# Mixer of a hybrid decoder layer, from whole-sequence phases to causal blocks of 512 tokens with paced table casts

## The diff under test

The first four stages become one. It goes over the sequence in four blocks of 512 tokens; a block has 20 slots (the first 16), and each slot holds one attention unit. A table places the other work of the mixer in the slots: the projections, convolution, gates and scan of the block that comes next, the group norms of this block, and the output projection, residual and second norm of the block before. Twenty-two slots ahead hold the first block's preparation, 14 at the end the last block's output. An attention unit now has 512 columns for each of two heads (76 units in place of 192); the bias is added in PSUM in place, the exponential reads PSUM, and the value products and denominators of all three dilations of a head pair and block add up in two PSUM banks, so that the adds on VectorE into accumulators go. The values are projected once; the rows are stored to DRAM and read back in the order of dilations 4 and 16. In dilation 16 a unit is made of 16 pieces of 32 queries. The input weights are cast once, stored as bfloat16 and read again for each later block. The square roots and sigmoids of the mixer become Ln, Exp and Tanh. The normalised rows for the expert layer go through DRAM. Of the 64 table casts 38 are issued one for every second attention unit, and 26 in the choice of the first block's experts.

```diff
+    CAST_M = 38
+
+    def slots(b):
+        return {-1: range(-2, 20), 0: range(16), 4: range(14)}.get(b, range(20))
+
+    def slot_of(b, base):
+        return base * 4 // 5 if b == 0 and base >= 0 else base
+
+    NEXT_BLOCK = {
+        -2: ("square1 0",),
+        -1: ("square1 1", "scale1 0"),
+        0: ("turn1 0", "square1 2", "scale1 1"),
+        1: ("turn1 1", "square1 3", "scale1 2"),
+        2: ("turn1 2", "scale1 3"),
+        3: ("turn1 3",),
+        4: ("x_chunk 0", "x_chunk 1"),
+        5: ("gate_chunk 0", "gate_chunk 1", "conv 0"),
+        6: ("values 0", "conv 1"),
+        7: ("values 1",),
+        8: ("lru_gates 0", "values 2", "lru_decay 0"),
+        9: ("values 3", "x_chunk 2", "lru_beta 0", "x_chunk 3"),
+        10: ("lru_scan 0", "conv 2"),
+        11: ("gate_chunk 2", "conv 3", "gate_chunk 3"),
+        12: ("keys 0",),
+        13: ("lru_gates 1", "keys 1", "lru_decay 1"),
+        14: ("keys 2", "lru_beta 1"),
+        15: ("keys 3", "lru_scan 1"),
+        17: ("queries 0",),
+        18: ("queries 1", "queries 2"),
+        19: ("queries 3",),
+    }
+    THIS_BLOCK = {
+        1: ("group_square 0", "group_sum 0", "group_rstd 0"),
+        2: ("group_scale 0",),
+    }
+    LAST_BLOCK = {
+        0: ("group_square 1", "group_sum 1", "group_rstd 1"),
+        1: ("group_scale 1",),
+        3: ("out 0", "out 1"),
+        4: ("out 2", "square2 0"),
+        5: ("out 3", "scale2 0"),
+        6: ("out 4", "turn2 0", "square2 1"),
+        7: ("out 5", "scale2 1"),
+        8: ("out 6", "turn2 1", "square2 2"),
+        9: ("out 7", "scale2 2"),
+        10: ("turn2 2", "square2 3"),
+        11: ("scale2 3",),
+        12: ("turn2 3",),
+    }
+
+    def side(b, s):
+
+        for table, t in ((LAST_BLOCK, b - 1), (THIS_BLOCK, b), (NEXT_BLOCK, b + 1)):
+            if 0 <= t < 4:
+                for base in table:
+                    if (base >= 0 or b < 0) and slot_of(b, base) == s:
+                        for name in table[base]:
+                            kind, j = name.split()
+                            yield t, kind, int(j)
+        if b + 2 < 4 and s - slots(b)[-1] - 1 in NEXT_BLOCK:
+            for name in NEXT_BLOCK[s - slots(b)[-1] - 1]:
+                kind, j = name.split()
+                yield b + 2, kind, int(j)
+
+    SHARED = {"turn1": 1, "x_chunk": 1, "gate_chunk": 1, "values": 1, "keys": 1, "queries": 1, "lru_gates": 4,
+              "group_sum": 1, "out": 1, "turn2": 1}
+    shared_bank = {}
+    count = 0
+    for b in range(-1, 5):
+        for s in slots(b):
+            for t, kind, j in side(b, s):
+                shared_bank[t, kind, j] = count
+                count += SHARED.get(kind, 0)
+
+    def x_bank(t, kind, j, part=0):
+        return 6 + (shared_bank[t, kind, j] + part) % 2
+
...
+    UNITS = [(b, c, kind) for b in range(4) for c in range(4)
+             for kind in (("n0", "n1", "m0", "f") if b == 0 else ("n0", "n1", "m0", "m1", "f"))]
+
...
+    def segments(b, kind):
+
+        t0 = 512 * b
+        if kind == "n0":
+            yield (t0, 1, 128), (0, 1, 256), 128
+            if b > 0:
+                yield (t0 - 128, 1, 128), (0, 1, 128), 0
+            yield (t0 + 128, 1, 128), (128, 1, 128), 384
+        elif kind == "n1":
+            yield (t0 + 256, 1, 128), (256, 1, 256), 128
+            yield (t0 + 128, 1, 128), (256, 1, 128), 0
+            yield (t0 + 384, 1, 128), (384, 1, 128), 384
+        elif kind == "f":
+            for r in range(16):
+                yield (r, 16, 32 * (b + 1)), (r, 16, 32), 32 * r
+        elif b == 0:
+            for r in range(4):
+                yield (r, 4, 128), (r, 4, 128), 128 * r
+        else:
+            for r in range(2 * int(kind[1]), 2 * int(kind[1]) + 2):
+                yield (t0 - 512 + r, 4, 128), (r, 4, 128), 256 * (r % 2)
+                yield (t0 + r, 4, 128), (r, 4, 128), 256 * (r % 2) + 128
...
+                        e.dma_start(out=v_d[i * 128:(i + 1) * 128, :], in_=V1[:, i % NV1, :]).then_inc(s_vst[i % 2], 16)
+                        if j == 3:
+                            for m in range(2):
+                                e.wait_ge(s_vst[m], 32 * (t + 1))
+                            rows = v_d[512 * t:512 * t + 512, :]
+                            e.dma_start(out=V4[:, t % 3, :, :].rearrange("p r c -> p (r c)"),
+                                        in_=rows.rearrange("(p r) c -> p (r c)", r=4)).then_inc(s_V4, 16)
+                            e.dma_start(out=V16[32 * t:32 * t + 32, :, :].rearrange("p r c -> p (r c)"),
+                                        in_=rows.rearrange("(p r) c -> p (r c)", r=16)).then_inc(s_V16, 16)
+                    if t == 0 and kind in ("x_chunk", "values", "keys", "queries") and j == 1:
+                        store_w({"x_chunk": 0, "values": 1, "keys": 3, "queries": 4}[kind])
+                    if t == 0 and kind == "x_chunk" and j == 3:
+                        store_w(2)
+                    if t < 3 and kind == "keys" and j == 3:
+                        load_w(5 * t + 5)
+                    if t < 3 and kind == "queries" and j == 3:
+                        load_w(5 * t + 6)
+                    if t >= 1 and kind == "gate_chunk" and j == 1:
...
+        def load_u2(b):
+            if b >= 3:
+                e.wait_ge(s_hps, 4 * NU * (b - 2))
+            e.dma_start(out=ub[b % 3][:], in_=u2_d[b]).then_inc(s_ub[b % 3], 16)
...
 
     def pool_program(e):
-        def load_chunk(q):
-            if 3 <= q < 11:
-                e.wait_ge(s_lps, 16 * ((q - 3) // 2) + 4 * ((q - 3) % 2) + 4)
-            elif q >= 11:
-                e.wait_ge(s_pps, 20 * ((q - 11) // 3) + (4, 8, 20)[(q - 11) % 3])
-            col = chunk_cols[q]
-            e.dma_start(out=wsl[q % 3][:], in_=w_in_src[:, :, col:col + 128]).then_inc(s_wsl[q % 3], 16)
-
-
-        def cast_tables(n0, n1):
-            for n in range(n0, n1):
-                dst, src = ((ub_d, peer_ut_d), (vb_d, peer_v_d))[n % 2]
-                a = 4 * (n // 2)
-                e.dma_start(out=dst[a:a + 4].rearrange("i p x -> (i p) x"),
-                            in_=src[a:a + 4].rearrange("i p x -> (i p) x")).then_inc(s_tab, 16)
-
+        def cast_table(n):
+            dst, src = ((ub_d, peer_ut_d), (vb_d, peer_v_d))[n % 2]
+            a = 4 * (n // 2)
+            e.dma_start(out=dst[a:a + 4].rearrange("i p x -> (i p) x"),
+                        in_=src[a:a + 4].rearrange("i p x -> (i p) x")).then_inc(s_tab, 16)
+
...
+        load_first_w(0)
         e.memset(ones_f[:], 1.0).then_inc(s_ones, 1)
         e.memset(ones_b[:], 1.0).then_inc(s_ones, 1)
-        phase_end(e, 1)
+        e.memset(hist[:], 0.0).then_inc(s_ones, 1)
+        e.memset(carry[:], 0.0).then_inc(s_ones, 1)
+        load_first_w(1)
         e.dma_start(out=wrg[:], in_=wrg_d).then_inc(s_wgl, 16)
         e.dma_start(out=wig[:], in_=wig_d).then_inc(s_wgl, 16)
-        for q in range(8):
-            load_chunk(q)
-            cast_tables(3 * q, 3 * q + 3)
-        phase_end(e, 2)
-        for c in range(4):
-            for q in range(8 + 3 * c, 11 + 3 * c):
-                load_chunk(q)
-                cast_tables(3 * q, 3 * q + 3)
-            e.memset(y3[:, c, :], 0.0).then_inc(s_mz, 1)
-            if c > 0:
-                e.wait_ge(s_yatt, c)
-            e.memset(dacc[:], 0.0).then_inc(s_mz, 1)
-        phase_end(e, 3)
-        cast_tables(60, 64)
+        for q in range(2, 5):
+            load_first_w(q)
         e.dma_start(out=wo[:], in_=w_out_d.rearrange("(k p) c -> p k c", p=128)).then_inc(s_wo, 16)
-        phase_end(e, 4)
+        for n in range(CAST_M):
+            e.wait_ge(s_S, 2 * n + 1)
+            cast_table(n)
+        phase_end(e, 1)
 
         def load_wq(m):
             if m >= NWQ:
...
-        load_v(1)
-        for z in range(NUT):
-            load_u(z)
         for g in range(FIRST, LAST):
+            if CAST_M < 64 and g < -14 and g % 2 == 0:
+                n = CAST_M + (g - FIRST) // 2
+                if n < 64:
+                    cast_table(n)
+            if g == -4:
+                for n in range(CAST_M + 26, 64):
+                    cast_table(n)
+                e.wait_ge(s_tab, 16 * 64)
+                load_v(0)
+                load_v(1)
+                for z in range(NUT):
+                    load_u(z)
             if g >= 0 and g + NUT < 16 * NU:
                 load_u(g + NUT)
             if g >= 8 and g % 4 == 0 and g // 4 < 4 * NU:
...
+        def values_tile(t, j):
+            bk = x_bank(t, "values", j)
+            qq = 5 * t + 1
+            wait_w(e, qq)
+            e.wait_ge(s_uT, 4 * t + 4)
+            take(bk, s_V1, 4 * t + j + 1)
+            for k in range(8):
+                ins = e.matmul(bank(bk), lhsT=uT[:, k, j * 128:(j + 1) * 128],
+                               rhs=wr[:, 4 * (qq % 2):4 * (qq % 2) + 4, k, :], start=(k == 0), stop=(k == 7))
+            ins.then_inc(s_pv, 1)
+
+        def lru_gates(t, p):
```

(221 more changed lines are left out.)

817 lines of the change are left out of this document (405 added, 412 removed).

## What the kernel has to compute

```python
D_MODEL, BATCH, SEQ = 1024, 8, 2048            # float32 throughout
DILATED_GROUPS = ((128, 1), (512, 4), (2048, 16))   # (window, dilation), 8 heads of 64
def hybrid_mixer(u, ...):
    z = u @ w_in                                # 1024 -> 2560: x | gate | q | k | v, 512 each
    xc = causal_depthwise_conv(x_lru, conv_w, conv_b)            # width 4
    # rg_lru: r, i = sigmoid of block-diagonal products (blocks of 64);
    # a = exp(-8 r softplus(-lam)); h_t = a h_{t-1} + sqrt(1 - a^2) i x
    y_lru = rg_lru(xc, ...) * gelu(gate)
    # per dilation d and residue class: band of 128 keys back (stride d), + T5 bias;
    # the three outputs are merged by their softmax denominators
    y_att = dilated_attention(q / 8, k, v, rel_bias)
    return concat([rmsnorm(y_lru), rmsnorm(y_att)]) @ w_out
h = x + hybrid_mixer(rmsnorm(x), ...)
h = h + peer_ffn(rmsnorm(h), ...)     # top 16 of 128x128 experts per head, 16384 experts, 8 heads
h = h + sigmoid(rmsnorm(h) @ w_ple_gate) * (p @ w_ple_proj)
out = rmsnorm(h)
```

## Where the time went without the edit

| what | before |
|---|---|
| median of 3 runs | 3973.34 us (3972.73 to 3976.46) |
| the profiled execution's own time | 3969.92 us |
| its span on the slowest core (cores: 3931.3 to 3968.3) | 3968.3 us |
| TensorE matmul busy | 2850.4 us (72%) |
| VectorE busy | 2303.1 us (58%) |
| ScalarE busy | 1120.2 us (28%) |
| table cast of 1 MB written, x64, issue to landing | 54.3 us and 52.8 us |

### Its profile

How to read it: one execution, slowest core, us unless ns; L and a number is a source line. 1 busy time by engine, 2 the same in 40 slices (tenths; PEclk the granted TensorE clock), 3 DMA queues, 4 the chain that set the end, 5 groups by cost and what they waited for, 6 DMA issues and landing times.

```text
span 3968.3 us, 48963 instructions; the slowest of 8 cores (3931.3 to 3968.3 us)
## 1 busy us (share of the span) xinstructions
PE 2850.4 (72%) x15600; PEld 1434.1 (36%) x15600; DVE 2303.1 (58%) x5127; ACT 1120.2 (28%) x1666; POOL 374.4 (9%) x503
## 2 busy tenths in 40 slices
PE   2322477672344239989899988999888999999555
PEld 1111244441122225444445444445444444444222
DVE  3243266665238996788846888846887742222234
ACT  4323133331121233223322233322133321111155
POOL 1000010000001001101011100011101111111000
PEclk9666676676787558999999999999999999999777
DMA  5993996701663117655569556569545566655422
GB/s 122 109 112 39 111 117 94 91 23 21 141 178 37 64 73 157 154 181 183 184 204 223 150 167 198 170 207 217 156 159 196 172 209 225 206 179 193 119 80 77
DMA packets 325737, 565.21 MB, mean 142 GB/s; under 512 B 98288, under 2 KB 232048, under 8 KB 315248
## 3 DMA queue, kind: packets, MB, share of 16 engines
q0 software_dynamic: 166032, 363.63, 42.4%
q1 hardware_dynamic: 159456, 198.45, 15.6%
HBM read 564.91 MB, written 159.38 MB: 183 GB/s over the span
## 4 chain that ended last, share of the span: by engine, by line
PE 57%; DVE 17%; issue 10%; another core or an unknown queue 6%; ACT 5%; DMA 4%; DVEq 1%; ACTq 0%; POOL 0%; SPq 0%; POOLq 0%
PE psall L680 19%; PE psall L692 19%; PE psall L595 3%; PE psall L669 2%; PE psall L638 2%; PE psall L737 2%; DMA wsl<-w_in 2%; DVE ohB L1154 2%; PE psall L620 2%; PE psall L524 2%; DVE ohB L1159 1%; PE psall L548 1%; DVE tS L1019 1%; ACT gstage L878 1%
## 5 line engine op out<-in xcount | busy, mean ns | idle before, releaser
L680 PE MATMUL psall<-uT,ut 128*128 128x512 bf16 x4096 | 950.8, 386 | 20.8 <-ACT hg L885 20.8
L692 PE MATMUL psall<-vt,act 128*128 128x512 bf16 x4096 | 925.2, 379 | 0.0
L680 PEld LDWEIGHTS psall<-uT,ut 128*128 128x128 bf16 x4096 | 403.2, 99 | 501.0 <-issue 55.8
L692 PEld LDWEIGHTS psall<-vt,act 128*128 128x128 bf16 x4096 | 400.8, 98 | 483.3
L885 ACT ACTIVATE hg<-psall 128x1024 bf16<-128x1024 f32 x256 | 262.2, 1024 | 1040.6 <-PE psall L680 1040.5
L1184 DVE TENSOR_TENSOR yacc<-yacc,psall 128x1024 f32<-128x1024 f32 x256 | 312.2, 1220 | 309.8 <-PE psall L692 309.5
L1170 DVE TENSOR_TENSOR act<-hg,gld 128x1024 bf16<-128x1024 bf16 x256 | 176.4, 689 | 488.0 <-ACT hg L885 486.2
L669 PE MATMUL psall<-ohA,ohB 128*128 128x128 bf16 x2048 | 226.2, 254 | 248.2 <-DVE ohB L1159 174.0
L878 ACT CAST gstage<-psall 128x512 bf16<-128x512 f32 x512 | 276.8, 589 | 412.2 <-PE psall L669 411.7
L453 POOL DMA_DIRECT2D ut<-u_bf x256 | 181.7, 710 | 1683.6 <-PE psall L680 1683.6
L669 PEld LDWEIGHTS psall<-ohA,ohB 128*128 128x128 bf16 x2048 | 180.7, 153 | 313.9 <-issue 296.6
(11 more groups left out here) (148 smaller groups left out, 3113.7 us busy)
## 6 DMA issues: line engine op xcount, KB each, us to landing
vt<-v_bf POOLq DMA_DIRECT2D x64, 2048.0 KB, 11.4
ut<-u_bf POOLq DMA_DIRECT2D x256, 512.0 KB, 4.8
gates<-gstage SPq DMA_DIRECT2D x64, 1024.0 KB, 4.8
gld<-gates SPq DMA_DIRECT2D x64, 1024.0 KB, 7.5
u_bf<-peer_ut POOLq DMA_DIRECT2D x32, 1024.0 KB, 54.3
v_bf<-peer_v POOLq DMA_DIRECT2D x32, 1024.0 KB, 52.8
wq<-peer_wq POOLq DMA_DIRECT2D x64, 256.0 KB, 5.8
xin<-x SPq DMA_DIRECT2D x16, 512.0 KB, 3.9
```

The source lines that it names most:

```text
L680: ins = e.matmul(bank(i2), lhsT=ut[z % NUT][:, i2, k, :], rhs=uT[:, k, b * 512:(b + 1) * 512], start=(k == 0), stop=(k == 7))
L692: ins = e.matmul(bank(2 + 4 * (tt % 2) + hf), lhsT=act[u % 2][:, i, tt * 128:(tt + 1) * 128], rhs=vt[u % 2][:, i, hf * 512:(hf + 1) * 512] ...
```

## Expected

No engine bounded the old mixer; TensorE would become busiest in the new one, at about 85%. From 3973 us, minus 430 for the mixer, plus 25 for the choice, gave 3568, said as 3570 us, range 3460 to 3700.

## On the chip

The kernel now needs 7.3% less time.

| what | before | after |
|---|---|---|
| median time | 3978.04 us (10 runs) | 3687.91 us (9 runs) |
| ratio of times, 95% interval | | 0.9271 (0.9260 to 0.9282) |
| profiled execution's own time; span | 3969.92; 3968.3 us | 3706.07; 3704.5 us |
| TensorE matmul busy | 2850.4 us | 2771.2 us |
| VectorE busy | 2303.1 us | 2144.9 us |

The ten and nine executions include four and one slow ones, which took some per cent longer; the medians of the others are 3975.5 and 3687.7 us, and the ratio is of these.

A forecast was written before the change was run, and what follows sets the result against it.

The forecast's parts named there:

- No engine bounds the mixer before; the stages wait: Mixer before the change, 1152 us: no engine bounds it; stages wait on one another and on DMA behind casts.
- TensorE gains 145 us of small products, to 610 us: Mixer: TensorE loses about 69 us of value projections, gains about 1,600 smaller attention products at 145 us, some 610 us.
- TensorE busy about 85% of the mixer: Changed mixer: TensorE becomes the busiest engine, about 85% of the stage, so 610 / 0.85 = about 720 us.
- The 38 casts fit beside attention: Attention: the 38 paced casts need 361 us of DMA, which fits beside it.
- The other 26 fit into the choice at +25 us: Choice stage, 363 us: 26 casts needing 247 us of DMA fit; 25 us added because query weights share their queue.
- The experts and the last part stay: Expert matmuls and last part of the kernel: their time does not change.
- -430 and +25: Mixer saves about 430 us, from 1152 to about 720 us; the choice stage gets 25 us longer.

## Afterwards

### Why the prediction was right, and where it was not

The measured time, 3687.9 us, is in the range of 3460 to 3700 us, but only 12 us below its upper edge; the forecast of 3570 us was 118 us too low.

**The main cause of the gain** is that the stages of the mixer run beside one another. Three kernels with the changed kernel's work and with their bias tables kept in SBUF show it. With the stages of a block put in sequence the kernel took 3843.5 us. With the stages other than attention beside one another, and attention still alone, it took 3723.7 us (-120 us). With these beside attention too it took 3679.5 us (-44 us), near the 3687.9 us of the changed kernel, which loads its tables 16 times. So 164 us of the 290 us are overlap. TensorE's waits for input weights went from 64 us to 18 and back to 42 us over these three kernels, so at most some 22 of the 164 us are loads that a sequence exposes, but how much of the rest is owed to the overlap with attention is not settled.

**The other 126 us are only bounded.** Moving the table casts, tried alone in the kernel before, made it 73 us faster (ratio 0.9815). Yet with all casts run ahead of everything, the mixer and the choice together came out 183 us shorter in the changed kernel, and the mixer alone 183 us shorter in the kernel before: casts cost as much after the change as before it. Without casts in the way the two kernels still differ by 274 us. So by these two measures the new places of the casts are worth between 16 us (290 - 274) and 73 us of the change, and 53 to 110 us are left for all else, such as the value projection done once (103.8 to 35.7 us of TensorE) and the adds that went; these were not taken apart.

**No engine bounds the mixer before; the stages wait: right.** TensorE was busy 537 of 1152 us. Its idle time fell from 615 to 327 us and its busy time only by 77 us.

**TensorE gains 145 us of small products, to 610 us: wrong.** It was busy 460 us. The step that failed is the price of 145 us for about 1,600 more small products. It came from 0.12 us for each matmul in the attention stage before, an average over wider products, 1536 of its 2976 matmuls being the value projection's. The value and denominator products with 32 queries follow one another in 0.018 us: 64 of them took 1.13 us. Where records that overlap are counted once, TensorE was busy with attention's products for 164 us before the change, with 1152 of them, and for 139 us after it, with 2760. The granted clock was higher after it (0.77 in the mixer, for 0.67 in attention before), which may be part of that.

**TensorE busy about 85% of the mixer: wrong, and the other way.** It was 460 of 787 us, 58%. The forecast took TensorE to become nearly the bound. In the trace the hand-over still holds the mixer: bias adds waited 195 us for scores, exponentials 216 us for bias adds, and TensorE itself 52 us for ScalarE's squares, 43 us for input weights and 37 us for VectorE to read out attention's sums in PSUM. With all casts run first it was still busy only 464 of 702 us, 66%. The two errors offset each other: 610 us at 85% gave 720 us, 460 us at 58% are 787 us, and 460 us at 85% would have been 540 us. That the mixer's time came near its forecast, 365 us saved for 430 us, is luck in this step: with only the busy time put right, the same sum would have said about 3390 us, outside the range.

**The 38 casts fit beside attention: only partly right.** Their 365 us of transfers do fit in time, but they are not free. With all casts ahead of the mixer it takes 702 us, 85 us less. TensorE's largest wait for DMA in the changed mixer was for the input weights that it reads again, 43.4 us.

**The other 26 fit into the choice at +25 us: the step that failed most for its size.** The choice took 93 us more. DMA had room on average (0.34 busy before), so the sum of 247 us of transfers was sound, but the order of issue was not read: 18 of the 26 casts are issued within 9 us. The five stores of gates that followed took 52.5 us (the median), for 3.9 us before, and ScalarE waited 100 us for them. Pacing the last 16 casts gave 38 us back. That is less than half: the choice then took 416 us, for 358 us with no casts in it, and the cause of these 58 us stays open. The kernel before, with the same cast placement, lost 84 us in the same stage.

**The experts and the last part stay: right,** 2453 and 2461 us.

The forecast, by what was measured in the traces: -365 for the mixer and +93 for the choice, where it had -430 and +25. The two misses have the same sign and come to 65 + 68 = 133 us; with the 8 us of the last stages they account for the profiled execution, which took 3706 us, 136 us over the forecast, and 18 us over the median.

### What to carry to other kernels

Before putting all stages beside the longest one, try them beside each other: here that was worth 120 us and needed no part of attention, though up to 46 us of it was hidden weight loads. When an experiment takes an overlap away, look for loads that it exposes, and count them apart. The gain of one part, measured alone in the old kernel, need not be its gain in the new one: moving 64 casts lowered their cost from 183 to 118 us in the kernel before, but in the changed kernel it was 183 us again. Ask which short transfers share the stretch, and pace the background by work that goes on through the whole stretch, not by a loop that runs ahead of it. Products with few columns should be priced from a row of their own kind, not from the average of wider ones.

### What the runs showed of the hardware

- Matmuls of 96 keys by 64 outputs with 32 columns are 0.2 us long each in the trace, but 64 of them, two heads in turn and each with a weight load of its own, took 1.13 us, 0.018 us each on average. Score products of 64 keys with 32 columns took 0.066 us each (32 in 2.12 us).
- A cast in DRAM of 2 MB read and 1 MB written took 9.6 us of all DMA engines when nothing else ran (612 us for 64, on all 8 cores at once), at 110 GB/s as the profile counts.
- With 18 such casts queued by GpSimd, 1 MB stores issued by SyncE took 52.5 us (the median of five), for 3.9 us in the same stage before; with the last 16 casts spread out they took 17.1 us.
- With the same work, TensorE's mean granted clock in the mixer was 0.70, 0.73 and 0.78 as its idle time went down. Full speed is the upper of its two levels, 2.4 GHz, and the lower is 1.2 GHz, so the mean says how the stretch was shared between them; in the expert matmuls it was 0.98.
